# Experts' down products in three split parts, with the weights split by ScalarE and GpSimd

### Which function is being tuned?

```python
def hmoe(x, w_group, b_group, w_erouter, b_erouter, w_gate, w_up, w_down):
    ...
    gates = pg_sel[:, None, None] * jax.nn.one_hot(g, N_GROUPS, dtype=jnp.float32)[:, :, None] * inner[:, None, :]
    a = jax.nn.silu(jnp.einsum('nd,gedf->ngef', xt, w_gate)) * jnp.einsum('nd,gedf->ngef', xt, w_up)
    y = jnp.einsum('ngef,gefd->nd', a * gates[..., None].astype(a.dtype), w_down)
    return y.reshape(B, T, D).astype(x.dtype)
```

### What does the change do?

The down products are made of three F32R parts as the gate/up ones are: 12 products a tile in place of 8. ScalarE copies the down weights of a tile to their high part (two instructions of 128x1024), GpSimd subtracts it from the raw weights for the low part (two of 128x1024), ScalarE and VectorE do the same for the transposed activations (128x256). The split down weights have one place, the raw ones two in place of four; a load of raw down weights is issued two turns later in SyncE's loop, and waits for GpSimd's subtraction of the tile two before. GpSimd's gathers are issued one tile earlier in relation to that work.

```diff
--- before.py
+++ after.py
@@ -43,6 +43,7 @@
 GU = 2 * D_EXPERT
 FK = D_EXPERT // P
 W_PLACES = 4
+DN_PLACES = 2
 W_AHEAD = 2
 ROW_PLACES = 3
 MOE_TILES = (TOP_K * (SEQ + N_SAMPLE) + N_EXPERTS * (P - 1)) // P
@@ -1982,8 +1983,9 @@
     t.tile_expert = keep("tile_expert", [1, MOE_TILES], I32)
     t.tile_load = keep("tile_load", [1, MOE_TILES], I32)
     t.tile_place = keep("tile_place", [1, MOE_TILES], I32)
+    t.tile_place_dn = t.logits[0:1, :, :].rearrange("p t n -> p (t n)")[:, 0:MOE_TILES].bitcast(I32)
     t.w_gu = keep("w_gate_up", [P, W_PLACES, 2, KC, D_EXPERT])
-    t.w_dn = keep("w_down", [P, W_PLACES, FK, D_MODEL])
+    t.w_dn = keep("w_down", [P, DN_PLACES, FK, D_MODEL])
     t.slot_rows = keep("slot_rows", [P, ROW_PLACES, D_MODEL])
     freed = t.w_gu[:, :, :, :, :].rearrange("p a c k n -> p (a c k n)").rearrange("p (t n) -> p t n", n=D_MODEL)
     t.x1_rows, t.g_final_row = freed[:, 0:TILES, :], freed[:, TILES, :]
@@ -2003,7 +2005,7 @@
     n = place_ahead(e)
     for c, w in enumerate((t.w_gate, t.w_up)):
         engine.dma_start(t.w_gu[:, n, c, :, :], w[e].rearrange("(p k) n -> p k n", p=P)).then_inc(t.w_ahead[e], 16)
-    engine.dma_start(t.w_dn[:, n, :, :], t.w_down[e].rearrange("(k p) n -> p k n", p=P)).then_inc(t.w_ahead[e], 16)
+    engine.dma_start(t.w_dn[:, (e + 1) % DN_PLACES, :, :], t.w_down[e].rearrange("(k p) n -> p k n", p=P)).then_inc(t.w_ahead[e], 16)
 
 
 def gather_rows(pool, t, tile):
@@ -2172,6 +2174,7 @@
                 link(dve.tensor_tensor_scan(turns[:, :], new[:, :], new[:, :], 0.0, ALU.add, ALU.bypass))
                 link(dve.tensor_copy(t.tile_place[:, :], turns[:, :]))
                 link(dve.tensor_scalar(t.tile_place[:, :], t.tile_place[:, :], W_PLACES - 1, None, ALU.bitwise_and))
+                link(dve.tensor_scalar(t.tile_place_dn[:, :], t.tile_place[:, :], DN_PLACES - 1, None, ALU.bitwise_and))
 
                 link(dve.scalar_tensor_tensor(here[:, :], te_row[:, :], 1.0, turns[:, :], ALU.add, ALU.is_equal))
                 link(dve.scalar_tensor_tensor(here[:, :], turns[:, :], float(W_AHEAD), here[:, :], ALU.is_le, ALU.mult))
@@ -2268,7 +2271,8 @@
         xT = sb("slot_rows_T", [P, 2, 2, KC, P], F32R)
         gate = sb("silu_gate", [P, 2, D_EXPERT])
         act_rows = sb("expert_act", [P, 2, D_EXPERT])
-        aT = sb("expert_act_T", [P, 2, FK, P])
+        aT = sb("expert_act_T", [P, 2, 2, FK, P], F32R)
+        dn_split = sb("w_down_split", [P, 2, FK, D_MODEL], F32R)
         y = sb("expert_out", [P, 2, D_MODEL])
         gu_ps = ps("gate_up_ps", [P, 2, GU])
         xT_ps = ps("slot_rows_T_ps", [P, 2, BANK])
@@ -2282,7 +2286,8 @@
         gu_hi, gu_lo = TileCount("w_gate_up_hi", 2), TileCount("w_gate_up_lo", 2)
         gu_done, silu = TileCount("gate_up_in_psum", 1), TileCount("silu_done", 1)
         a_done, aT_done = TileCount("act_done", 1), TileCount("aT_in_psum", 1)
-        aT_kept = TileCount("aT_kept", 1)
+        aT_hi, aT_kept = TileCount("aT_hi_kept", 1), TileCount("aT_kept", 1)
+        dn_hi, dn_lo = TileCount("w_down_hi", 2), TileCount("w_down_lo", 2)
         y_done = TileCount("y_in_psum", 2)
         y_kept = [TileCount("y_half0_kept", 1), TileCount("y_half1_kept", 1)]
 
@@ -2290,12 +2295,37 @@
 
             return engine.value_load(t.tile_place[0:1, tile:tile + 1], min_val=0, max_val=W_PLACES - 1)
 
+        def place_dn(engine, tile):
+
+            return engine.value_load(t.tile_place_dn[0:1, tile:tile + 1], min_val=0, max_val=DN_PLACES - 1)
+
+        def raw_dn(engine, tile, c):
+            return w_dn[:, bass.ds(place_dn(engine, tile), 1), :, c * BANK:(c + 1) * BANK].rearrange("p a k n -> p (a k) n")
+
+        def low_dn(engine, tile):
+            for c in range(2):
+                raw, cols = raw_dn(engine, tile, c), slice(c * BANK, (c + 1) * BANK)
+                dn_hi.reached(engine, tile, c)
+                own_wait(engine, t)
+                engine.tensor_tensor(dn_split[:, 1, :, cols], raw, dn_split[:, 0, :, cols].bitcast(F32), ALU.subtract)\
+                      .then_inc(dn_lo.sem, 1)
+
         PRODUCTS = ((0, 0), (1, 0), (0, 1))
 
         with nc.Block() as block:
 
             @block.sync
             def _(sp):
+                def load_dn(tile):
+                    e = sp.value_load(t.tile_expert[0:1, tile:tile + 1], min_val=0, max_val=N_EXPERTS - 1)
+                    load = sp.value_load(t.tile_load[0:1, tile:tile + 1], min_val=0, max_val=1)
+                    at = place_dn(sp, tile)
+                    dn_lo.reached(sp, tile - DN_PLACES, 1)
+                    own_wait(sp, t)
+                    sp.dma_start(w_dn[:, bass.ds(at, 1), :, :].rearrange("p a k n -> p (a k) n"),
+                                 t.w_down[bass.ds(e, 1), :, :].rearrange("e (k p) n -> p (e k) n", p=P),
+                                 cond=load).then_inc(dn_loaded[tile % W_PLACES], 16)
+
                 for tile in range(MOE_TILES):
                     e = sp.value_load(t.tile_expert[0:1, tile:tile + 1], min_val=0, max_val=N_EXPERTS - 1)
                     load = sp.value_load(t.tile_load[0:1, tile:tile + 1], min_val=0, max_val=1)
@@ -2308,11 +2338,10 @@
                         sp.dma_start(w_gu[:, bass.ds(at, 1), n, :, :].rearrange("p a k n -> p (a k) n"),
                                      w[bass.ds(e, 1), :, :].rearrange("e (p k) n -> p (e k) n", p=P),
                                      cond=load).then_inc(gu_loaded[tile % W_PLACES], 16)
-                    y_done.reached(sp, tile - W_PLACES, 1)
-                    own_wait(sp, t)
-                    sp.dma_start(w_dn[:, bass.ds(at, 1), :, :].rearrange("p a k n -> p (a k) n"),
-                                 t.w_down[bass.ds(e, 1), :, :].rearrange("e (k p) n -> p (e k) n", p=P),
-                                 cond=load).then_inc(dn_loaded[tile % W_PLACES], 16)
+                    if tile >= 2:
+                        load_dn(tile - 2)
+                load_dn(MOE_TILES - 2)
+                load_dn(MOE_TILES - 1)
                 gu_lo.reached(sp, MOE_TILES - 1, 1)
                 own_wait(sp, t)
                 load_combine_inputs(sp, t)
@@ -2322,9 +2351,16 @@
                 for tile in range(ROW_PLACES):
                     gather_rows(pool, t, tile)
                 clear_left(pool, t)
-                for tile in range(ROW_PLACES, MOE_TILES):
+
+                def gather(tile):
                     xT_done.reached(pool, tile - ROW_PLACES, 1)
                     gather_rows(pool, t, tile)
+
+                gather(ROW_PLACES)
+                for tile in range(MOE_TILES):
+                    if tile + ROW_PLACES + 1 < MOE_TILES:
+                        gather(tile + ROW_PLACES + 1)
+                    low_dn(pool, tile)
 
             @block.tensor
             def _(pe):
@@ -2359,18 +2395,15 @@
                     last.then_inc(aT_done.sem, 1)
 
                 def down(tile):
-                    u, at = tile % 2, place(pe, tile)
+                    u = tile % 2
                     aT_kept.reached(pe, tile)
-                    pe.wait_ge(dn_loaded[tile % W_PLACES], 16 * (tile // W_PLACES) + 16)
-                    if tile < W_AHEAD:
-                        pe.wait_ge(t.w_ahead[tile], 48)
                     for c in range(2):
                         y_kept[c].reached(pe, tile - 1)
-                        own_wait(pe, t)
+                        dn_lo.reached(pe, tile, c)
                         for k in range(FK):
-                            last = pe.matmul(y_ps[:, c, :], aT[:, u, k, :],
-                                             w_dn[:, bass.ds(at, 1), k, c * BANK:(c + 1) * BANK]
-                                             .rearrange("p a n -> p (a n)"), start=(k == 0), stop=(k == FK - 1))
+                            for m, (a, b) in enumerate(PRODUCTS):
+                                last = pe.matmul(y_ps[:, c, :], aT[:, u, a, k, :], dn_split[:, b, k, c * BANK:(c + 1) * BANK],
+                                                 start=(k == 0 and m == 0), stop=(k == FK - 1 and m == 2))
                         last.then_inc(y_done.sem, 1)
 
                 turn_rows(0)
@@ -2420,6 +2453,12 @@
                         dve.wait_ge(y_stored[u], 16 * (tile // 2))
                     dve.tensor_copy(y[:, u, BANK:D_MODEL], y_ps[:, 1, :]).then_inc(y_kept[1].sem, 1)
 
+                def low_act(tile):
+                    u = tile % 2
+                    aT_hi.reached(dve, tile)
+                    dve.tensor_tensor(aT[:, u, 1, :, :], aT_ps[:, 0:FK * P].rearrange("p (k c) -> p k c", c=P),
+                                      aT[:, u, 0, :, :].bitcast(F32), ALU.subtract).then_inc(aT_kept.sem, 1)
+
                 split_gu(0)
                 split_rows(0)
                 for tile in range(MOE_TILES):
@@ -2428,6 +2467,7 @@
                     multiply(tile)
                     if tile + 1 < MOE_TILES:
                         split_rows(tile + 1)
+                    low_act(tile)
                     if tile:
```

(15 more changed lines are left out.)

### What did one profiled run look like?

One profiled execution on the slowest core, in us unless ns is written; L12 is line 12 of the kernel. 1 busy time (PEld: TensorE's weight loads), 2 busy tenths in 40 slices (PEclk: granted clock), 3 DMA queues, 4 the chain that ended last, 5 costly groups with the idle time before them and its releaser, 6 DMA issues. The chain is left out here.

```text
span 1522.6 us, 26211 instructions
## 1 busy us (share of the span) xinstructions
PE 1329.0 (87%) x8895; PEld 962.6 (63%) x8895; DVE 797.3 (52%) x1118; ACT 665.7 (44%) x1086; POOL 149.9 (10%) x175
## 2 busy tenths in 40 slices
PE   7999999996898989768999898699849999999940
PEld 6878888884665655455656665588637666666720
DVE  4321122104555565537777777644366676666637
ACT  5410222013555565545556565423235556556612
POOL 1000000000000000100000000000011222222026
PEclk9999999998998999979999999899959999999975
DMA  5622432276686878547789795354277997632277
GB/s 200 206 89 74 129 122 85 78 225 205 229 274 225 289 246 307 179 163 240 255 261 309 246 327 174 119 167 152 111 274 276 410 410 275 211 121 96 84 289 256
DMA packets 159645, 319.15 MB, mean 210 GB/s; under 512 B 21815, under 2 KB 50906, under 8 KB 155418
## 3 DMA queue, kind: packets, MB, share of 16 engines
q1 hardware_dynamic: 146666, 274.48, 52.6%
q0 software_dynamic: 7200, 26.22, 5.1%
q10 hardware_dynamic: 5648, 16.78, 2.8%
HBM read 318.79 MB, written 55.77 MB: 246 GB/s over the span
## 5 line engine op out<-in xcount | busy, mean ns | idle before, releaser
L2398 DVE TENSOR_TENSOR w_gate_up_split<-w_gate_up,w_gate_up_split 128x2048 fp32r<-128x2048 f32 x64 | 143.8, 2288 | 109.1 <-ACT w_gate_up_split L2447 108.4
L2349 PE MATMUL gate_up_ps<-w_gate_up_split,slot_rows_T 128*128 128x512 f32 x768 | 186.0, 398 | 4.1 <-DVE slot_rows_T L2406 4.0
L327 PE MATMUL proj_ps<-w_in_split,x_T_hi 128*128 128x512 f32 x576 | 183.5, 395 | 0.0
L2349 PEld LDWEIGHTS gate_up_ps<-w_gate_up_split,slot_rows_T 128*128 128x128 f32 x768 | 143.3, 190 | 39.4 <-DVE slot_rows_T L2406 10.3
L1181 PE MATMUL turns_and_scores_ps<-ident,pages 128*128 128x128 f32 (+1 forms) x1088 | 149.3, 284 | 18.4 <-issue 7.5
L1181 PEld LDWEIGHTS turns_and_scores_ps<-ident,pages 128*128 128x128 f32 (+1 forms) x1088 | 124.9, 148 | 52.6 <-issue 52.1
L2447 ACT ACTIVATE w_gate_up_split<-w_gate_up 128x2048 fp32r x62 | 115.3, 1908 | 33.6 <-issue 33.6
L327 PEld LDWEIGHTS proj_ps<-w_in_split,x_T_hi 128*128 128x128 f32 x576 | 109.0, 189 | 22.6
L461 ACT ACTIVATE proj_rows<-proj_ps,sum_squares 128x512 f32<-128x512 f32 x36 | 24.8, 690 | 224.4 <-PE proj_ps L327 220.2
L2371 PE MATMUL expert_out_ps<-w_down,expert_act_T 128*128 x256 | 115.3, 593 | 1.3 <-ACT expert_out L2477 1.3
L1713 PE MATMUL mix_out_ps<-w_out_split,oT_split 128*128 128x512 f32 x432 | 105.1, 400 | 9.4 <-DVE oT_split L1775 9.4
(11 more groups left out here) (231 smaller groups left out, 1940.5 us busy)
## 6 DMA issues: line engine op xcount, KB each, us to landing
pages<-in_cache_s SPq DMA_DIRECT2D x256, 256.0 KB, 4.4
pages<-in_cache_d SPq DMA_DIRECT2D x226, 256.0 KB, 4.5
w_gate_up<-in_w_gate SPq DMA_DIRECT2D x34, 1024.0 KB, 8.2
w_gate_up<-in_w_up SPq DMA_DIRECT2D x34, 1024.0 KB, 10.1
w_down<-in_w_down SPq DMA_DIRECT2D x34, 1024.0 KB, 12.1
scratch_moe_out<-expert_out ACTq DMA_DIRECT2D x32, 512.0 KB, 4.2
w_in_now<-in_w_in SPq DMA_DIRECT2D x48, 256.0 KB, 3.1
pages_ahead<-in_cache_d SPq DMA_DIRECT2D x30, 256.0 KB, 3.4
```

The source lines that it names most:

```text
L327: last = pe.matmul(pj_ps[:, n % PJ_BANKS, :], h[:, k, at], w[g % 2][:, k, :], start=(k == 0 and m == 0), stop=(k == KC - 1 and m == 2))
L2349: last = pe.matmul(gu_ps[:, u, :], xT[:, u, a, k, :], gu_split[:, u, b, k, :], start=(k == 0 and m == 0), stop=(k == KC - 1 and m == 2))
L2398: dve.tensor_tensor(gu_split[:, u, 1, at, :].rearrange("p k (c n) -> p k c n", c=2), raw[:, at, :, :], gu_split[:, u, 0, at, :].bitcast(F3 ...
```

### What were the times without the change?

| | us |
|---|---|
| median of 3 runs (1521.27 to 1527.04) | 1521.99 |
| profiled execution | 1524.4 |
| its span | 1522.6 |

### What did the forecast say?

TensorE barely set the expert stage's pace, with a ScalarE/VectorE loop almost as long, expected to lose: 1522 + 19 (ScalarE's copies) + 37 (GpSimd holding VectorE) = 1578. Predicted 1575 us, 8 times in 10 between 1535 and 1612.

### Faster or slower?

Run time went up by 3.8%.

The changed kernel takes 1579.07 us (median of 3 runs, 1577.76 to 1582.15) against 1521.99 us; the ratio is 1.038, with a 95% interval of 1.0354 to 1.0406. The profiled execution has a span of 1577.3 us.

A forecast was written before the change was run, and what follows sets the result against it.

The forecast's parts named there:

- the sum: Whole kernel: 1522 + 19 (ScalarE's shift) + 37 (VectorE held by GpSimd) = 1578 us; without exclusion 1541.
- the main mechanism: Expert stage: VectorE instructions with two SBUF inputs and GpSimd ones reading SBUF block each other; 37 us over 31 tiles.
- two terms of the sum: Expert stage: VectorE's start slipping behind GpSimd, 37 us, and the longer loop from ScalarE's copies, 19 us.
- The hold: Expert stage: GpSimd's subtractions make VectorE's start slip by 0 to 2.5 us, counted 1.2 a tile, 37 us.
- GpSimd's start: Expert stage: GpSimd's two subtractions start after ScalarE's copies, about 2.2 us after the tile's start.
- ScalarE's delay: Expert stage: two copies shift ScalarE's gate/up split by 1.4 us; loop about 10.9 us, +0.6 a tile, +19 us.
- TensorE's gain: Expert stage: down products go from 3.60 to 2.91 us a tile, 0.70 less, 22 us over 32 tiles.
- The later loads of the down weights: Expert stage: down weights arrive two tiles ahead, about 20 us against 12 to land; counted as nothing.
- a second loop: Expert stage: ScalarE's gate/up split, VectorE's low part, multiply and row split, almost as long as TensorE's 10.28 us tile.

### Why was the prediction right, and which of its terms were not?

The time forecast was 1575 us (the sum gave 1578), the measured one 1579.07, and the direction and the main mechanism hold: VectorE held by GpSimd was the largest term. That the number is so close is in part luck: two terms of the sum were off in opposite ways, by 15 to 18 us each, and cancelled.

**The main cause.** VectorE's subtraction of the gate/up weights has two inputs in SBUF, and it stands nearly still while GpSimd's new subtraction, which reads SBUF too, runs. In the changed kernel GpSimd's pair ran from 1404.98 to 1409.76 us and VectorE's first instruction from 1407.79 to 1411.90: it ended 2.14 us after GpSimd, where alone it takes 2.29 us. The mean of the instruction went from 2288 to 3138 ns, 54.6 us over its 64 executions, against a loss of 57 us. With GpSimd's subtractions left out, and ScalarE's copies kept, the kernel took 1525 us. With GpSimd at least as long at work in the same places, but only writing, it took 1528 us. With ScalarE's copies left out it took 1528 us as long as GpSimd's pair ended at VectorE's start, and 1577 us once the same pair was started 1.6 us later. Of these 49 us, 38.0 are longer instructions of VectorE and about 7 a later start of ScalarE's gate/up split, since GpSimd was started late by a wait added to ScalarE's queue. The Trainium skill (SBUF — State Buffer, Who interferes with whom) has this rule: VectorE and GpSimd share a pair of SBUF ports as an exclusive lock, and a VectorE instruction with two SBUF inputs contends with a GpSimd one that reads SBUF, not with one that only writes it. Both halves agree with these runs: a pair of 6.28 us against the reading GpSimd, 4.49 us against the writing one.

**The hold was under-sized.** The forecast put it at 1.2 us a tile, 37 us in all, from a GpSimd instruction of 0.95 to 2.9 us starting 2.2 us after the tile's start and a start of VectorE at 5.5 us. GpSimd's start was right in number (2.16 us after the activations' transpose) and not in its reason: the forecast had GpSimd wait for both copies, but it waits for the first alone, which starts 0.84 us after the transpose and takes 1.06 us. GpSimd's instruction took 2.40 us, and VectorE was ready at 4.98 us; the hold was 6.28 - 4.49 = 1.79 us a tile. The Trainium skill (GPSIMD Engine Reference, 3.1 Elementwise — side-by-side cycle accounting) lists 4497 ns for an addition of 2048 float32 elements with two inputs; two of 1024 took 4.66 to 4.78 us in the tiles looked at here.

**ScalarE's delay was over-sized.** The forecast had the gate/up split on ScalarE shifted by 1.4 us by its two copies, and charged 0.6 us a tile for it, 19 us in all. The shift was 0.78 us. With GpSimd's subtractions left out, which keeps the shift, the kernel was 0.24% slower than before (0.09 to 0.39%), about 4 us. The loop that holds this split, VectorE's low part, its multiply of the activations and their transpose shows where the shift went (us between starts, one tile of each kernel):

| | before | without GpSimd's subtractions | changed |
|---|---|---|---|
| transpose to gate/up split on ScalarE | 2.43 | 3.17 | 3.27 |
| to VectorE's subtractions | 2.15 | 2.15 | 2.15 |
| to VectorE's multiply | 4.41 | 4.41 | 6.21 |
| to the next transpose | 1.27 | 0.59 | 0.47 |
| sum | 10.26 | 10.32 | 12.10 |

The 0.74 us of delay in the first row are paid back by 0.68 us in the fourth: the transpose stands behind the down products on TensorE, and those are shorter. What is left is the third row, the hold: 1.80 us.

The cause given for the shift was only one of two. Without the copies the split still started 2.82 us after the transpose, with them 2.83 us. The other cause is a chain of waits: ScalarE's next store waits for VectorE's half of the outputs, and that half now stands behind VectorE's new subtraction of the activations, 0.41 us; the store was issued 1.72 us after the transpose where it was 0.94 us before, and the split starts about 1.1 us after the store's issue. But the copies fill the same time to its end: with them ScalarE stood idle 0.4 us in all ahead of its splits, where it had 33.6 us before and 56.5 us with the copies left out. So either is about enough to hold the split back. To leave out the copies alone didn't bring it forward; that to move the order alone wouldn't either is an estimate from these times and was not run.

**TensorE's gain is real and went into the delay.** Forecast were 0.70 us a tile; the down products went from 3.60 to 2.97 us, so 0.63. It covered ScalarE's delay, as the table shows, and anything beyond became waiting: with 4 products in place of 12 the kernel took 1578 us, with a wait of 3.39 us for the multiply in a tile. Without GpSimd's subtractions TensorE still waited 0.72 us a tile for the split rows. Only with ScalarE's copies and GpSimd's subtractions both left out, and the output half kept ahead of the activation subtraction, did the kernel come to 1515 us, 0.46% faster than before (0.29 to 0.63%). That is what three parts would bring with the weights' split for nothing and that order; against it the split as placed costs 64 us (1579 - 1515), of which the whole change shows 57. How much of the last 10 us, from 1525 to 1515, came from the order and how much from the missing copies wasn't parted.

**Not counted.** Behind the last tile TensorE now waits 4.66 us for GpSimd's low part, since no other work stands between; from the last silu to the last store it is 4.4 us more. The later loads of the down weights, which the forecast counted as nothing, cost nothing that shows: ScalarE's copies had 0.3 us of idle time ahead of them in all, none of it put down to a transfer.

### What carries over to other kernels?

Ahead of moving elementwise work to GpSimd, lay its time in a tile over VectorE's instructions with two SBUF inputs: what overlapped here was lost to VectorE nearly in full (1.82 of 1.97 us in one tile), and it shows as longer instructions and not as idle time. And what the pacing engine saves is worth little where a second loop is as long: here TensorE's weight load already waited 0.25 us for that loop in a tile before the change, and the 0.63 us saved only covered a delay of that loop. Where leaving a step out also moves the start of another, run the one with the other put back in its place before you read a cause out of the time.

### What did the runs show of the hardware?

GpSimd's subtraction was never the one that was held: its 64 instructions took 2.34 to 2.43 us. In the tiles looked at it was the first to start, so these runs don't show what happens where VectorE is first.

TensorE's granted clock fell in one of two neighbouring tiles of the changed kernel. The time from a silu to the next goes on in pairs of about 13.7 and 10.5 us, with three exceptions in 30, so it looks to have fallen in about every second tile. The view of stretches (us busy and count of PE, PEld, DVE, ACT, POOL, then the clock, the DMA share and GB/s), for the gate/up products of two neighbouring tiles:

```profile
1391.48:1398.70 7.22, 7.22 (x26) 5.83 (x27) 3.87 (x3) 5.81 (x6) 4.75 (x2) 0.79 0.18 74
...
1403.57:1410.70 7.13, 7.13 (x35) 6.01 (x36) 3.78 (x3) 7.07 (x8) 5.01 (x3) 1.00 0.40 145
```

At 0.79 the 24 products took 7.17 us, at 1.00 5.74 us; 1.00 is the 2.4 GHz level, and 0.79 would be the mean of a stretch with some time at 1.2 GHz. The slow stretch came behind the tile in which TensorE had waited 1.58 us for the multiply and 0.76 us for the rows. It cost nothing, because the tile with the slow products then waits less for the multiply, and both last 12.1 us. In the trace of before, with TensorE busy for 306.4 of 308 us of the stage (1148 to 1456 us), the mean clock was 1.00.
